# A float32 network of ten stages on one core: the layout of a joint operand, a third pair of weight halves, and another order in the feed-forward stages

## The edit

The two halves of the activations lie token columns side by side for each k, so that the joint operand of 512 columns is one run. A third pair of places for weight halves is put into the spare place, and the chunks from f10 on take the three in turn. In the feed-forward stages `hi` and `lo` of a chunk come earlier in the programs of ScalarE and VectorE. The down banks are claimed after gate and up of group 1. In f10 the products for the means come between the two halves of the second gate chunk; ScalarE copies the first gate banks instead of VectorE; and the two reciprocals and multiplications of the norm are replaced: the root is taken of mean_x * EPS + EPS * EPS + mean_of_squares_with_gain.

```diff
-    h_halves = [k_view(h_both[:, j * KD * T:(j + 1) * KD * T], T) for j in range(2)]
-    h_pairs = h_both.rearrange("p (j k t) -> p j k t", j=2, k=KD)
+    h_pairs = k_view(h_both, 2 * T)
+    h_halves = [h_pairs[:, :, j * T:(j + 1) * T] for j in range(2)]
...
-    turn = {key: n for n, key in enumerate(halved)}
+    early = [key for key in halved if key[0] in ("ab", "lru")]
+    halves_of = {key: n % 2 for n, key in enumerate(early)} | {key: n % 3 for n, key in enumerate(halved[len(early):])}
...
         def square_mean(s, b):
-            claim(b, *((vec, "mean_of") if s == "f10" else (acted, "rms", s)))
+            claim(b, acted, "rms", s)
...
-        def split_products(key, b, s):
+        def split_products(key, b, s, between=None):
             w = weights(key)
             for f in range(2):
+                if f and between:
+                    between()
                 PE.wait_ge(remainder, key, f)
                 for k in range(KD):
                     PE.wait_ge(remainder, "h", s, k)
-                    mm(bank[b + f], w[0][:, f, k, :], h_pairs[:, :, k, :], start=k == 0, stop=False)
+                    mm(bank[b + f], w[0][:, f, k, :], h_pairs[:, k, :], start=k == 0, stop=False)
...
             gate_up_of(0)
-            for q in range(4):
-                claim(4 + q, vec, "x", s, q)
             for g in range(1, N_GRP):
                 gate_up_of(g)
+                if g == 1:
+                    for q in range(4):
+                        claim(4 + q, vec, "x", s, q)
                 down(g - 1)
...
         def mean_final():
+            DVE.wait_ge(products, "ms", "f10")
+            seq(V.tensor_scalar(rinv_final, bank[7][:, 0:T], EPS, EPS * EPS, ALU.mult, ALU.add))
+            seq(V.tensor_tensor(mean_of, rinv_final, bank[7][:, T:2 * T], ALU.add), "mean_of")
+
+        def scale_final():
+            DVE.wait_ge(acted, "rms_final")
+            seq(V.reciprocal(rinv, mean_of), "rinv", "f10")
+
+        def x_final():
             DVE.wait_ge(acted, "rms", "f10")
             seq(V.reciprocal(rinv_final, root[:, 0:T]))
-            seq(V.tensor_tensor(rinv, rinv_final, rinv_final, ALU.mult))
-            seq(V.tensor_tensor(mean_of, rinv, bank[7][:, T:2 * T], ALU.mult), "mean_of")
```

The order in VectorE's program of a feed-forward stage (ScalarE's is its mirror, with the halves at the same places):

```diff
-            for n in range(N_GRP):
-                if n:
+            last = N_GRP - 1
+            sum_squares(s)
+            lo((s, "g", 1))
+            if s == "f10":
+                final_squares()
+                joined("up", 0)
+                mean_final()
+                lo((s, "u", 1), (0,))
+                scale_final()
+                scaled("gate", 0)
+                lo((s, "u", 1), (1,))
...
+            scaled("up", 0)
+            lo((s, "d", 0))
+            hidden(0)
+            for n in range(1, N_GRP):
+                if n > 1:
                     lo((s, "d", n - 1))
...
+                joined("gate", n)
                 scaled("gate", n)
...
+                lo((s, "d", n) if n == last else (s, "g", n + 1))
+                joined("up", n)
                 scaled("up", n)
...
+                if n < last:
+                    lo((s, "u", n + 1))
                 hidden(n)
```

More of the change, by code:

```diff
@@ L229, in build @@
     lent, lent_at = place("expert_ring_b", 3 * EXP_F)
-    spare_place, _ = place("spare_place", EXP_F)
+    spare_place, spare_at = place("spare_place", EXP_F)
     assert top[0] <= nc.sbuf_top
@@ L235, in build @@
     further_places = [work[:, 0:EXP_F], spare_place]
-    w_halves = [[place(f"w_{h}{i}", RING_F, F32R, lent_at + 4 * (2 * i + j) * RING_F)[0]
-                 for j, h in enumerate(("hi", "lo"))] for i in range(2)]
+    w_halves = [[place(f"w_{h}{i}", RING_F, F32R, where + 4 * j * RING_F)[0] for j, h in enumerate(("hi", "lo"))]
+                for i, where in enumerate((lent_at, lent_at + 8 * RING_F, spare_at))]
     h_both, _ = place("h_both", 2 * KD * T, F32R, lent_at + 16 * RING_F)
-    h_halves = [k_view(h_both[:, j * KD * T:(j + 1) * KD * T], T) for j in range(2)]
-    h_pairs = h_both.rearrange("p (j k t) -> p j k t", j=2, k=KD)
+    h_pairs = k_view(h_both, 2 * T)
+    h_halves = [h_pairs[:, :, j * T:(j + 1) * T] for j in range(2)]
     hid_halves = [[place(f"hid_{h}{i}", GF * T, F32R, ring3_at + 4 * (2 * i + j) * GF * T)[0]
@@ L294, in build @@
     square_sum, final_sum = work[:, NORM_F:NORM_F + 2 * T], work[:, NORM_F + 2 * T:NORM_F + 3 * T]
-    root, mean_of = work[:, NORM_F + 3 * T:NORM_F + 4 * T + TT], work[:, NORM_F + 3 * T:NORM_F + 4 * T]
+    root, mean_of = work[:, NORM_F + 3 * T:NORM_F + 4 * T + TT], final_sum
     rinv_squared = final_sum
@@ L335, in build @@
     halved = [key for key, _, split in chunks if split]
-    turn = {key: n for n, key in enumerate(halved)}
+    early = [key for key in halved if key[0] in ("ab", "lru")]
+    halves_of = {key: n % 2 for n, key in enumerate(early)} | {key: n % 3 for n, key in enumerate(halved[len(early):])}
+    held_by, held_before = {}, {}
+    for key in halved:
+        held_before[key] = held_by.get(halves_of[key])
+        held_by[halves_of[key]] = key
     splits = set(halved)
@@ L358, in half_of @@
     def half_of(key, f, j):
-        ap = w_halves[turn[key] % 2][j][:, f * D:(f + 1) * D]
+        ap = w_halves[halves_of[key]][j][:, f * D:(f + 1) * D]
         return ap if by_rows(key) else k_view(ap, P)
     def weights(key):
-        return [w.rearrange("p (f j n) -> p f j n", f=2, n=P) for w in w_halves[turn[key] % 2]]
+        return [w.rearrange("p (f j n) -> p f j n", f=2, n=P) for w in w_halves[halves_of[key]]]
     STAGES = ["ab", "moe0", "lru", "moe1", "f10", "m0", "f20", "f11", "m1", "f21"]
@@ L545, in wide_products @@
         def wide_products(key, b, s):
-            w = [k_view(m, 2 * CHUNK) for m in w_halves[turn[key] % 2]]
+            w = [k_view(m, 2 * CHUNK) for m in w_halves[halves_of[key]]]
             for tt in range(TT):
@@ L867, in gate_up_of @@
             def gate_up_of(g):
+                mean_in = ("g", 1) if s == "f10" else None
                 for kind, b in GLU_BANK.items():
+                    key = (s, kind[0], g)
                     for f in range(2):
-                        claim(b + f, vec, "joined", s, kind, g)
-                    if (s, kind[0], g) in AS_LOADED:
+                        claim(b + f, *((acted, "part") if key in AS_LOADED else (vec, "joined")), s, kind, g)
+                    if key in AS_LOADED:
                         first_products(s, b)
                     else:
-                        split_products((s, kind[0], g), b, s)
-                if g == 0:
+                        split_products(key, b, s, (lambda: square_mean(s, 7)) if key[1:] == mean_in else None)
+                if g == 0 and not mean_in:
                     square_mean(s, 7)
@@ L1034, in hi @@
             for f in halves:
-                if turn[key] >= 2:
-                    ACT.wait_ge(products, *used(halved[turn[key] - 2], f))
+                if held_before[key]:
+                    ACT.wait_ge(products, *used(held_before[key], f))
                 if key[0] in ("lru", "f10"):
-                    ACT.wait_ge(products, *last_of(0 if key[0] == "lru" else 1, "b", turn[key] % 2))
+                    where = ("b", halves_of[key]) if halves_of[key] < 2 else ("w", 1)
+                    ACT.wait_ge(products, *last_of(0 if key[0] == "lru" else 1, *where))
                 S.copy(half_of(key, f, 0), tile_of(slot(key), key, f)).then_inc(rounded.up(key, f), 1)
@@ L1281, in part @@
                 ACT.wait_ge(products, (s, kind[0], n), 1)
-                if n > (s == "f10" and kind == "gate"):
-                    ACT.wait_ge(vec, "joined", s, kind, n - 1)
-                S.copy(two(part_f[kind]), ps[:, b:b + 2, T:2 * T]).then_inc(acted.up("part", s, kind, n), 1)
+                if (s, kind, n) == ("f10", "gate", 0):
+                    ins = S.copy(silu_f[0], bank[b])
+                else:
+                    if n > (s == "f10" and kind == "gate"):
+                        ACT.wait_ge(vec, "joined", s, kind, n - 1)
+                    ins = S.copy(two(part_f[kind]), ps[:, b:b + 2, T:2 * T])
+                ins.then_inc(acted.up("part", s, kind, n), 1)
             def silu(n):
@@ L1294, in hid_hi @@
                 S.copy(hid_halves[n % 2][0], hid_f[n % 2]).then_inc(rounded.up("hid", s, n), 1)
-            for n in range(N_GRP):
-                if n:
-                    hi((s, "d", n - 1))
[L1299 to L1309, removed]
+            last = N_GRP - 1
+            hi((s, "g", 1))
+            part("gate", 0)
+            hi((s, "u", 1))
+            part("up", 0)
+            if s == "f10":
+                rms_final()
+            rms_later(s, 7)
+            hi((s, "d", 0))
+            silu(0)
+            hid_hi(0)
+            for n in range(1, N_GRP):
+                if n > 1:
+                    hi((s, "d", n - 1))
+                part("gate", n)
+                hi((s, "d", n) if n == last else (s, "g", n + 1))
                 silu(n)
```

(45 more changed lines are left out.)

## The program it belongs to

```python
def rms_norm(x, g):
    xf = x.astype(jnp.float32)
    y = xf * lax.rsqrt(jnp.mean(jnp.square(xf), axis=-1, keepdims=True) + EPS)
    return y.astype(x.dtype) * g
...
def swiglu(h, w_gu, w_down):
    g, u = jnp.split(h @ w_gu, 2, axis=-1)
    return (jax.nn.silu(g) * u) @ w_down
...
def second_block(...):
    for l in range(DEPTH):
        x = x + 0.5 * swiglu(rmsnorm(x, ln_ffn1[l]), w_ffn1_gu[l], w_ffn1_down[l])
        h = rmsnorm(x, ln_mix[l])
        z = h @ w_in[l]
        ...
        x = x + (g_pool * a + g_attn * b) @ w_out[l]
        x = x + 0.5 * swiglu(rmsnorm(x, ln_ffn2[l]), w_ffn2_gu[l], w_ffn2_down[l])
    return x
```

## Where the time went without the edit

| | |
|---|---|
| median of 3 runs | 2161.6 us (2161.59 to 2164.2) |
| profiled execution | 2162.14 us, span 2160.2 us |
| TensorE (PE) busy | 1895.7 us, 88% of the span |
| VectorE (DVE) busy | 988.8 us, 46% |
| ScalarE (ACT) busy | 684.3 us, 32% |
| 1145 to 2160 us | PE 995.23, DVE 685.10, ACT 491.88 us busy; granted clock 0.99 to 1.00 |
| products of 512 columns in `split_products` | 1,392, mean 400 ns |
| products of 256 columns in `split_products` | 1,392, mean 281 ns |
| `hi` of half a chunk (ACT) | 374, mean 1049 ns |
| `lo` of half a chunk (DVE) | 374, mean 1225 ns |

### Profiler output for the unedited kernel

How to read it: one execution, slowest core, us unless ns; L and a number is a source line. 1 busy time by engine, 2 the same in 40 slices (tenths; PEclk the granted TensorE clock), 3 DMA queues, 4 the chain that set the end, 5 groups by cost and what they waited for, 6 DMA issues and landing times.

```text
span 2160.2 us, 32406 instructions
## 1 busy us (share of the span) xinstructions
PE 1895.7 (88%) x14390; PEld 1491.5 (69%) x14390; DVE 988.8 (46%) x1395; ACT 684.3 (32%) x1005; POOL 39.2 (2%) x46
## 2 busy tenths in 40 slices
PE   9987767767998876776789999999999999999999
PEld 7954433334885433333469989989998998989998
DVE  5622110011762111011177667666668666766665
ACT  5310000000651000000054455445446445435443
POOL 0000000000000000000000003000000000300000
PEclk9999999898999998889999999999999999999999
DMA  9799999999869999999965544345544544435551
GB/s 398 279 386 428 427 428 428 427 427 422 360 268 396 428 428 428 427 427 428 422 241 182 189 176 162 131 178 198 190 176 177 194 176 175 157 128 201 186 188 59
DMA packets 61634, 622.47 MB, mean 288 GB/s; under 512 B 6832, under 2 KB 6960, under 8 KB 10288
## 3 DMA queue, kind: packets, MB, share of 16 engines
q1 hardware_dynamic: 61488, 620.32, 71.5%
HBM read 619.24 MB, written 1.05 MB: 287 GB/s over the span
## 4 chain that ended last, share of the span: by engine, by line
PE 64%; DMA 21%; DVE 9%; ACT 3%; issue 2%; SPq 1%; ACTq 0%; DVEq 0%
PE ps L530 15%; PE ps L531 7%; DMA expert_ring_a<-in_moe_w_down 7%; PE ps L493 7%; DMA dense_ring<-in_moe_w_down 7%; PE ps L495 6%; PE ps L494 6%; PE ps L748 6%; PE ps L736 4%; DMA work<-in_moe_w_down 3%; PE ps L725 3%; PE ps L759 3%; PE ps L1000 3%; DVE w_lo L1418 2%; DMA spare_place<-in_moe_w_down 2%; DMA expert_ring_b<-in_moe_w_down 2%
## 5 line engine op out<-in xcount | busy, mean ns | idle before, releaser
L1418 DVE TENSOR_TENSOR w_lo<-dense_ring,w_hi 128x1024 fp32r<-128x1024 f32 x374 | 448.6, 1225 | 257.8 <-ACT w_hi L1039 257.1
L530 PE MATMUL ps<-h_both,w_hi 128*128 128x512 f32 x1392 | 496.3, 400 | 6.1 <-DVE work L1849 3.3
L1039 ACT CAST w_hi<-dense_ring 128x1024 fp32r<-128x1024 f32 x374 | 381.3, 1049 | 193.7 <-PE ps L531 128.7
L531 PE MATMUL ps<-h_both,w_lo 128*128 128x256 f32 x1392 | 391.7, 281 | 0.0
L530 PEld LDWEIGHTS ps<-h_both,w_hi 128*128 128x128 f32 x1392 | 262.6, 189 | 71.8 <-DVE work L1849 3.7
L531 PEld LDWEIGHTS ps<-h_both,w_lo 128*128 128x128 f32 x1392 | 264.0, 190 | 0.0
L1746 DVE TENSOR_TENSOR work<-work,ps 128x256 f32<-128x256 f32 x32 | 13.5, 421 | 479.5 <-ACT work L1228 479.5
L493 PE MATMUL ps<-hid_hi,w_hi 128*128 128x256 f32 x704 | 199.4, 283 | 4.8 <-DVE w_lo L1418 4.8
L494 PE MATMUL ps<-hid_lo,w_hi 128*128 128x256 f32 x704 | 199.2, 283 | 0.0
L495 PE MATMUL ps<-hid_hi,w_lo 128*128 128x256 f32 x704 | 199.1, 283 | 0.0
L493 PE MATMUL ps<-h_both,w_hi 128*128 128x256 f32 x656 | 188.7, 288 | 7.0 <-DVE scratch L2033 5.2
(11 more groups left out here) (283 smaller groups left out, 2700.8 us busy)
## 6 DMA issues: line engine op xcount, KB each, us to landing
dense_ring<-in_dense SPq DMA_DIRECT2D x204, 1024.0 KB, 4.8
expert_ring_a<-in_moe_w_gate SPq DMA_DIRECT2D x20, 2048.0 KB, 42.2
expert_ring_b<-in_moe_w_up SPq DMA_DIRECT2D x20, 2048.0 KB, 41.2
dense_ring<-in_moe_w_gate SPq DMA_DIRECT2D x18, 2048.0 KB, 39.8
expert_ring_a<-in_moe_w_up SPq DMA_DIRECT2D x16, 2048.0 KB, 40.3
dense_ring<-in_moe_w_down SPq DMA_DIRECT2D x16, 2048.0 KB, 35.7
expert_ring_a<-in_moe_w_down SPq DMA_DIRECT2D x15, 2048.0 KB, 44.4
expert_ring_b<-in_moe_w_down SPq DMA_DIRECT2D x14, 2048.0 KB, 44.8
```

The source lines that it names most:

```text
L530: mm(bank[b + f], w[0][:, f, k, :], h_pairs[:, :, k, :], start=k == 0, stop=False)
L531: ins = mm(bank[b + f][:, 0:T], w[1][:, f, k, :], h_halves[0][:, k, :], start=False, stop=k == KD - 1)
L1039: S.copy(half_of(key, f, 0), tile_of(slot(key), key, f)).then_inc(rounded.up(key, f), 1)
L1418: V.tensor_tensor(half_of(key, f, 1), tile_of(slot(key), key, f), half_of(key, f, 0).bitcast(F32), ALU.subtract).then_inc(remainder.up(key ...
```

## Timing with the edit

Change in run time: -1.0%.

| | before | after |
|---|---|---|
| median, us | 2162.9 (2161.59 to 2164.71, 4 runs) | 2140.56 (2138.4 to 2144.6, 4 runs) |
| span of the profiled execution, us | 2160.2 | 2140.1 |
| PE busy, us | 1895.7 | 1890.9 |

The ratio after to before is 0.9898, with a 95% interval of 0.988 to 0.9917. The time fell by 22.3 us, and the span of the profiled executions by 20.1 us.

The account below looks back on a forecast made before the run. The prediction took TensorE to bound the kernel from the fifth stage on, with gains only at edges. Its terms, 5 + 4 + 2 = 11 us off 2161.6, gave 2150.5 us, range 2140 to 2158.

Parts of the forecast that it names:

- That TensorE bounds these stages and that gains lie only at edges: From the fifth stage on, TensorE busy 995 of 1015 us; no waits inside steady groups, so gains only at a few edges.
- Part belongs to the mixer, which keeps its order: Waits for w_lo at last down chunks and following starts: part of the 7.1 us is the mixer's, so about 4 taken.
- Last down chunks, 4 us off 7.1: Last down chunk of four stages and starts after: halves one chunk ahead take about 4 of 7.1 us waits for w_lo.
- First feed-forward stage, 5 us for the means: Waits of 3.3 us for the final sum and 3.3 for VectorE's mean: 5 of 6.6 us taken, rest returning at first down product.
- The wait for VectorE's mean was put down to the emptying of the up banks behind it: First feed-forward stage: TensorE waits 3.3 us for VectorE's mean, which stands ahead of the emptying of the up banks.
- Joint operand, 2 us: Pairs of 512 and 256 columns: one run of 512 might be read faster, 11 us over 1,392 pairs; 2 us counted.
- The other side: Two remainders ahead of each emptying of up banks cost TensorE 0.4 us in 44 groups, giving 2168 us; chance slower 0.04.

## Looking back

### Why the prediction was right in direction and short in size

The main cause of the outcome is that TensorE, which bounds the last six stages, lost most of its waits at their edges, while its products kept their pace. Of 20.1 us between the two profiled executions, 7.4 lie in the two mixers and come from the third pair of weight halves; 5.5 come from the halves of the last down chunk of the four feed-forward stages, made one chunk ahead; about 3 are left in the three later feed-forward stages, where the down banks are now claimed later (a claim is TensorE's wait until the last reader of a bank is done); and about 4 in the rest of the first feed-forward stage. The forecast was a fall of 11 us, to 2150.5, with a range of 2140 to 2158; measured were 2140.56 us and a fall of 22.3, twice as much. The median lies 0.56 us inside the range and two of the four runs lie below it, so that it falls inside is luck.

- **That TensorE bounds these stages and that gains lie only at edges: right.** The pair of 512 and 256 columns in `split_products` takes 0.353 us from start to start before and after.
- **"Part belongs to the mixer, which keeps its order", so nothing was counted for the mixers: this is the step that failed.** It cost the forecast 7.4 to 7.8 us. An unchanged order still runs earlier when its engine is no longer held up. ScalarE works in order, and with two pairs it stood at a rounded half until TensorE had released one (19.1 us in the first mixer); behind it VectorE got its remainders late and emptied a gate bank late, for which TensorE waited 5.2 us over two mixers. In the second mixer about 1.5 us of lower clock followed one of these waits (granted clock 0.57 over 4 us), which the idle time does not show. The row stood in the waits of before and was left out. With the third pair put alone into the old kernel that wait was gone and the mixers fell from 144.5 and 145.1 us to 140.9 each; with it taken out of the new kernel they went back to 144.5 and 145.4. The Trainium skill ("Perfetto Trace Analysis", section "Per-instruction lifecycle") says that ScalarE's and VectorE's queues are strictly first in, first out; the trace agrees: between two halves that were held for 1.89 and 1.77 us ScalarE did nothing else. The Trainium skill ("Perfetto Trace Analysis", section "Optimization Strategy") says that a gap which repeats on the bounding engine can mean too few buffers; here the four gaps in the mixers were that, since a third pair removed them, and the gaps at the last down chunks, which repeat just as well, were a matter of order, since they stayed with the third pair (5.9 us) and went with the order.
- **Last down chunks, 4 us off 7.1: undersized.** It measured 5.5 us when only those halves were made late again. The remaining waits for weight remainders, 0.3 to 0.55 us at the stages' starts, stayed.
- **The later claim of the down banks was not counted.** TensorE waited at the old place for ScalarE's root of the mean in the three later feed-forward stages, shown as 1.7 us in all. From the last mean product to the second product behind it took 1.29 us in place of 0.45, so 0.8 us a stage. Claiming early in the new kernel costs even 5.6 us in one run, since the root is taken later in its order.
- **First feed-forward stage, 5 us for the means: near in size, in part by luck.** The stage fell by 5.5 us, of which 1.4 belong to the last down chunk, so 4.1 remain. By starts, 2.8 us less are waited for the final sum, 3.6 us less for VectorE's mean, and 1.9 us of lower clock behind these waits are gone; given back are 2.1 us at the first down product, where the forecast looked for it, 0.4 inside the second up chunk, and about 1.5 us of lower clock behind them. The clock was in no term of the forecast, and its two falls nearly cancel; another execution with the same code of this stage kept its clock and took 194.0 us in place of 195.5. The means in the middle of the gate chunk bring little: with them ahead of the whole chunk the stage took 194.4 us, 0.4 more than with them inside at the same clock.
- **The wait for VectorE's mean was put down to the emptying of the up banks behind it: a wrong reading.** Rows of the kernel before show VectorE's mean (L1849), its emptying of the up banks (L1882), and TensorE's next product. TensorE started 0.05 us after the mean was done and 0.67 us before the up banks were empty. What held it was again the early claim of the down banks: VectorE's mean is the last reader of one of them. So the later claim takes this wait away too; it was not tried alone in this stage.

```profile
1112.30 0.42 DVE L1849 TENSOR_TENSOR work<-rinv,ps 128x256 f32<-128x256 f32 x1
1112.75 0.69 DVE L1882 TENSOR_TENSOR work<-ps,work 128x512 f32<-128x512 f32 x1
...
1112.77 0.80 PE L530 MATMUL ps<-h_both,w_hi 128*128 128x512 f32 x1 [3.27 <-DVE work L1849]
```

- **Joint operand, 2 us: wrong.** With the old layout put back the last six stages took 1044.6 us against 1044.9. The 0.227 us for 512 columns, from which a gain was worked out, was measured in the mixer's first chunk, where the layout had nothing to do with it.
- **The other side did not come.** Two remainders ahead of each emptying of the up banks cost TensorE nothing in the groups; it shows no wait there.

A second reason why the sum came out short is how idle time was read. An idle time of 1.20 us ahead of the last down chunk delayed the next start by 1.35 us, and one of 0.56 us behind the mean products by 0.73. The Trainium skill ("Perfetto Trace Analysis", section "Per-instruction lifecycle") says that TensorE's ends are estimated by the profiler and not observed. The trace agrees: a product shown as 0.28 us long is followed by the next 0.12 us later, so idle time counted from that end leaves out about 0.16 us of each stop.

### What to carry to other kernels

Where one engine bounds a stage, read every wait of it, also in stages whose code the change leaves alone: a shared pool of buffers acts on all its users, and an engine that works in order passes a wait on to everything behind it. Size a wait by the step from start to start against the usual step, not by the idle time shown. Before a wait is put down to an operation, check in the timeline that it ends just after that operation. Try each part of a bundle alone, with the granted clock beside each stage: here the third pair and the order nearly added up, the layout was worth nothing, and 1.5 us of clock hid what the place of the means was worth, 0.4 us.

### What the runs showed of the hardware

- **A wait can cost the clock as well.** In the first feed-forward stage of the kernel before, TensorE was idle for 3.3 us twice, with one short group of products between, and then the granted clock stood at 0.50, the level of 1.2 GHz. Pairs took 0.64 us from start to start, and six of them 4.01 us in place of 2.12, so 1.9 us were lost beyond the waits. These are its stretches:

```profile
1108.00:1112.00 4.00, 0.70 (x2) 0.30 (x2) 3.32 (x5) 2.46 (x4) 0.00 (x0) 0.76 0.34 133
1112.00:1116.00 4.00, 3.23 (x10) 2.74 (x11) 3.93 (x6) 2.18 (x3) 0.00 (x0) 0.50 0.00 0
1116.00:1120.00 4.00, 4.00 (x23) 3.53 (x22) 3.78 (x5) 0.64 (x2) 0.00 (x0) 0.88 0.73 260
```

The Trainium skill ("TensorE: Matmul & The Clock Gate", section "What's actually happening") says that TensorE falls to half its clock after idling and gets it back after a time of work; the trace agrees in both. But idling of the same length does not always bring a fall. A wait of 1.9 us in the first feed-forward stage was followed by one in the kernel after and in two others with the same order (clock 0.97 from 1110 to 1170 us) and by none in two more (1.00), which makes about 1.5 us of that stage. In one execution of the kernel before, waits of 1.87 us at the same place of the two mixers were followed by a clock of 1.00 in the first and of 0.57 in the second. What decides was not tried.
- **At the full clock the columns do not pass at the clock's rate.** 768 columns took 0.353 us, 0.46 ns each, in both layouts; at 1.2 GHz they took 0.64 us, 0.83 ns each, which is one per cycle. At 2.4 GHz one per cycle would be 0.42 ns. Why a tenth is missing at the full clock was not tried.
